# Weights of the second attention read behind the first attention's last scores, half of an output product and a down projection moved there

### What is the reference?

```python
def gqa_mixer(h, hc, p, cos, sin, with_ctx_out):
    k, v, q, g = jnp.split(h @ p["w_in"], cuts, axis=-1)
    ...
    o = sweep_query_blocks(lambda qb: gqa_attend(qb, k_all, v_all), q).reshape(B, S, GQA_WIDTH)
    y = (o * jax.nn.silu(g)) @ p["w_out"]          # 1024 x 1024, the output product
    ...
x = x + gate[:, None, :] * y

def mla_mixer(h, hc, p, cos, sin, with_ctx_out):
    cuts = [MLA_KV_LORA, MLA_CTX_COLS, MLA_CTX_COLS + MLA_Q_LORA]    # 256, 288, 672
    kv_a, k_r, q_a, g = jnp.split(h @ p["w_in"], cuts, axis=-1)      # w_in is 1024 x 1696
    ...
    proj_c = hc @ w_ctx                            # context rows: columns 0 to 288 alone
```

### Which lines change?

The reads of columns 288 to 672 and 672 to 1696 leave `fetch2` and become `fetch3`, which is yielded in turn G-1, behind the last scores and behind the last group's transfers in SyncE's order. The gate's first turn and its multiplication go into turn G-3; the first four of the eight matmuls of each half of the last output product go to turns G-2 and G-1, and `kv` of tile 0 goes to turn G-1, all ahead of the last weighing. The banks of the scores are declared free behind the last exponential at `scores_end` instead of at `attention_end`, and two products get fixed banks. No arithmetic is added or dropped.

```diff
--- before.py
+++ after.py
@@ -3042,6 +3042,8 @@
                 yield ("keys_end",)
             yield from slot
         todo, place = [], 0
+        first, second = ([("lat",) + x for x in m.order(i)] for i in range(2))
+        products = out_slots(NTT - 1)
         for g in range(-1, G + 1):
             if g + 1 < G:
                 n, p, _ = st.pairs[g + 1]
@@ -3049,13 +3051,20 @@
                     starts = list(itertools.accumulate((places(x) for x in range(g, g + 8)), initial=0))
                     todo, place = dealt(window(n), starts[-1] if n + 1 < NTT else 26, starts), 0
                 yield ("score", g + 1)
-            if g == G:
-                yield from gate_turns(NTT - 1)[0]
-                yield ("gTe", NTT - 1, 0)
             if g > 0:
                 yield ("weigh", g - 1)
                 if (g - 1) % 4 == 3:
                     yield ("consume", st.pairs[g - 1][0], (g - 1) // 4 % 2, g - 1)
+            if g == G - 2:
+                for slot in products[:4]:
+                    yield from slot
+            elif g == G - 1:
+                yield ("scores_end", g)
+                yield ("lat", "fetch3")
+                yield from first
+                for slot in products[9:13]:
+                    yield from slot
+                yield gate_turns(NTT - 1)[0][0]
             if g < G:
                 for u in range(places(g)):
                     if g >= 0 and u == 0 and not st.by_transfer(g):
@@ -3063,6 +3072,10 @@
                     if place < len(todo):
                         yield from todo[place]
                     place += 1
+                    if g == G - 3 and u == 3:
+                        yield gate_turns(NTT - 1)[0][1]
+                    elif g == G - 3 and u == 4:
+                        yield ("gTe", NTT - 1, 0)
                     if g + 1 < G and u == exp_at(g, 0):
                         yield ("exp", g + 1, 0)
                     if g + 1 < G and u == exp_at(g, 1):
@@ -3077,24 +3090,19 @@
                     if g + 1 < G and st.by_transfer(g + 1) and u == places(g) - 1:
                         yield ("move_a", g + 1)
         yield ("attention_end", G - 1)
-        first, second = ([("lat",) + x for x in m.order(i)] for i in range(2))
-        products = out_slots(NTT - 1)
-        yield ("gT", NTT - 1, 1)
-        yield from first[:1]
-        yield ("gTe", NTT - 1, 1)
-        for slot in products[:8]:
+        yield from (("gT", NTT - 1, 1), second[0], ("gTe", NTT - 1, 1))
+        for slot in products[4:9]:
             yield from slot
-        yield from first[1:]
-        yield from products[8]
-        yield from second
-        for slot in products[9:]:
+        yield from second[1:]
+        for slot in products[13:]:
             yield from slot
 
+    late_banks = {("gT", NTT - 1, 1): 4, ("o", NTT - 1, 1): 2}
     turns_of_banks, around, own = {False: itertools.cycle((4, 5)), True: itertools.cycle((5, 6))}, [False], {}
 
     def claim(*what):
 
-        own[what] = next(turns_of_banks[around[0]])
+        own[what] = late_banks[what] if what in late_banks else next(turns_of_banks[around[0]])
         return own[what]
 
     def pe_product(kind, n, lhs, w, half, kk, ready):
@@ -3138,10 +3146,11 @@
                 m.t["dead"], m.feed.junk_free = t["mm"], t["q", NTT - 1]
                 m.feed.x_free, m.feed.h_free = feed.x_free, [t["mm"], t["qb"]]
             ahead[0](*x)
+        elif kind == "scores_end":
+            for b in range(5):
+                free[b] = st.t["exp", x[0], 1]
         elif kind == "attention_end":
             around[0] = False
-            for b in range(5):
-                free[b] = st.t["exp", x[0], 1]
             free[7] = st.free7
             m.feed.junk, m.feed.junk_free, m.feed.banks, m.feed.own_banks[2] = m.junk, st.weighed.at, (4, 5), (4, 3)
         elif kind == "keys_end":
@@ -3657,6 +3666,7 @@
             sp.e.dma_start(rope, a["c_rope"].rearrange("(n p) c -> p n c", p=P)[:, :, 128:192]).then_inc(*row_in.up(16))
         elif kind == "fetch2":
             sp.e.dma_start(m.wil[:, :, 0:288], wv[:, :, 0:288]).then_inc(*kv_in.up(16))
+        elif kind == "fetch3":
             sp.e.dma_start(m.wil[:, :, 288:672], wv[:, :, 288:672]).then_inc(*q_in.up(16))
             sp.e.dma_start(m.wig, wv[:, :, 672:1696]).then_inc(*g_in.up(16))
         elif kind == "weights2":
```

### What does the profiler show before the change?

How to read it: one execution, slowest core, us unless ns; L and a number is a source line. 1 busy time by engine, 2 the same in 40 slices (tenths; PEclk the granted TensorE clock), 3 DMA queues, 4 the chain that set the end, 5 groups by cost and what they waited for, 6 DMA issues and landing times.

```text
span 3335.3 us, 54473 instructions
## 1 busy us (share of the span) xinstructions
PE 3205.4 (96%) x22465; PEld 1850.2 (55%) x22465; DVE 1719.3 (52%) x2642; ACT 1058.4 (32%) x1775; POOL 701.5 (21%) x735
## 2 busy tenths in 40 slices
PE   9999999999899998999999999879999999999999
PEld 4566566664433333444555555555546777577764
DVE  3555665554411114725666666742236666566641
ACT  2333433311111113443333333322224444344420
POOL 0322223212100002313433434421021000210000
PEclk9999999999999999999999999989999999999999
DMA  3122111123689989902444333452000000000002
GB/s 124 30 67 71 49 49 64 70 73 127 257 312 375 368 306 385 333 26 61 110 113 113 110 108 108 135 174 90 13 0 14 1 1 15 26 1 1 1 30 72
DMA packets 152397, 365.52 MB, mean 110 GB/s; under 512 B 25446, under 2 KB 67878, under 8 KB 138966
## 3 DMA queue, kind: packets, MB, share of 16 engines
q1 hardware_dynamic: 103072, 273.81, 23.8%
q10 hardware_dynamic: 42166, 63.07, 6.0%
q0 software_dynamic: 6912, 25.17, 2.0%
HBM read 345.67 MB, written 55.10 MB: 120 GB/s over the span
## 4 chain that ended last, share of the span: by engine, by line
PE 83%; DVE 7%; ACT 4%; DMA 2%; issue 2%; SPq 1%; POOL 1%; ACTq 0%; DVEq 0%; POOLq 0%
PE ps L3105 12%; PE ps L467 9%; PE ps L1876 7%; PE ps L3127 5%; PE ps L3862 4%; PE ps L2540 4%; PE ps L2389 4%; PE ps L4158 3%; PE ps L3516 3%; PE ps L1290 3%; PE ps L1896 3%; PE ps L3849 3%; PE ps L3794 2%; PE ps L2344 2%; PE ps L2750 2%
## 5 line engine op out<-in xcount | busy, mean ns | idle before, releaser
L3105 PE MATMUL ps<-sb 128*128 128x512 f32 x960 | 433.5, 599 | 7.7 <-DVE sb L3312 4.8
L467 PE MATMUL ps<-sb 128*128 128x512 f32 x704 | 345.5, 611 | 0.6 <-ACT sb L669 0.6
L3105 PEld LDWEIGHTS ps<-sb 128*128 128x128 f32 x960 | 175.1, 190 | 204.7 <-issue 194.1
L2447 DVE TENSOR_REDUCE sb<-ps 128x2 f32<-128x2560 f32 (+1 forms) x80 | 191.8, 2397 | 173.8 <-PE ps L3127 173.8
L2110 POOL TENSOR_TENSOR sb<-sb 128x1 f32<-128x1 f32 (+3 forms) x114 | 131.9, 1158 | 687.5 <-DVE sb L2106 687.3
L2502 POOL COPY sb<-sb 32x640 f32<-32x640 f32 x256 | 199.9, 781 | 345.4 <-DVE sb L2464 304.0
L2457 ACT ACTIVATE sb<-ps,sb 128x1280 f32<-128x1280 f32 (+1 forms) x160 | 183.5, 1152 | 258.5 <-DVE sb L2447 241.3
L2289 ACT ACTIVATE sb<-ps,sb 128x1280 f32<-128x1280 f32 x128 | 170.0, 1329 | 288.3 <-DVE sb L2373 288.3
L1876 PE MATMUL ps<-sb 128*64 128x512 f32 x1024 | 228.4, 599 | 4.0 <-DMA sb<-in_exp_up 3.0
L2464 DVE STREAM_TRANSPOSE sb<-sb 128x1280 f32<-128x1280 f32 x128 | 187.9, 1494 | 69.4 <-ACT sb L2457 68.5
L3127 PE MATMUL ps<-sb 64*128 64x256 f32 (+1 forms) x832 | 173.1, 546 | 22.9 <-ACT sb L2457 21.3
(11 more groups left out here) (395 smaller groups left out, 4963.4 us busy)
## 6 DMA issues: line engine op xcount, KB each, us to landing
sb<-in_exp_gate SPq DMA_DIRECT2D x65, 1024.0 KB
sb<-in_exp_up SPq DMA_DIRECT2D x65, 1024.0 KB
sb<-in_exp_down SPq DMA_DIRECT2D x65, 1024.0 KB
sb<-sb SPq DMA_DIRECT2D x512, 80.0 KB, 2.4
sb<-in_l_w_mod ACTq DMA_DIRECT2D x12, 2048.0 KB, 16.8
sb<-sb ACTq DMA_DIRECT2D x256, 80.0 KB, 2.5
d_ys<-sb ACTq DMA_DIRECT2D x32, 512.0 KB, 4.2
d_ys<-sb SPq DMA_DIRECT2D x64, 256.0 KB, 6.4
```

What stands on the lines that cost most here:

```text
L467: ins = pe.e.matmul(k.bank(6 + half), wt[i % 2][:, kk, :], xT[:, kk, half_of(half)], start=kk == 0, stop=kk == 7)
L2447: dve.e.tensor_reduce(self.mx[:, i:i + 2], src, AX, ALU.min).then_inc(*self.maxed.up())
L3105: ins = pe.e.matmul(k.bank(b), lhs[:, kk, :], w[:, kk, 512 * half:512 * half + 512], start=kk == 0, stop=kk == 7)
```

### How long did it take before?

| | before |
|---|---|
| median of 3 runs | 3340.65 us |
| profiled execution, its own time | 3336.6 us |
| its span | 3335.3 us |
| TensorE busy | 3205.4 us (96%) |
| VectorE, ScalarE, GpSimd busy | 1719.3, 1058.4, 701.5 us |
| mean DMA rate over the span | 110 GB/s |
| TensorE busy in 2180 to 2190 us | 4.33 of 10 us, granted clock 0.83 |
| TensorE busy in 2210 to 2220, 2220 to 2230, 2230 to 2240 us | 6.65, 6.65, 3.10 of 10 us |
| TensorE busy in each stretch of 20 us from 2250 to 2450 | 20.00 of 20 us, granted clock 1.00 |
| DMA rate in 2170 to 2180 us | 360 GB/s |

### Faster or slower?

New time over old: 0.9933, so faster.

The kernel after the change takes 3318.66 us (median of 6 runs, 3312.42 to 3327.72), against 3341.43 us before (6 runs on the same chip, 3338.45 to 3344.47). The ratio is 0.9933, 95% interval 0.9916 to 0.9951; between the medians lie 22.8 us. The profiled execution took 3312.42 us, its span is 3311.1 us (before: 3335.3 us).

What follows compares the result with a forecast made beforehand. TensorE was taken to bound the kernel, through its idle time in the first attention's last tile. Gains of 6.5 (reads) + 9.9 (tail) - 0.5 (row loads) = 16 us gave 3324.5 us, 8 in 10 between 3317 and 3333 us.

Steps and rivals of the forecast that it cites:

- What bounds the kernel: TensorE bounds the kernel before and after; only its idle time in the last tile of the first attention counts.
- The wait behind the reads: First attention's last tile: a weighing waited 5.67 us behind large reads, then took 4.12 instead of 2.40; gain 6.5 us.
- The 0.9 us kept back: Of 7.4 us at that weighing, only 6.5 us counted, since the small read and the exponentials remain.
- The tail: Around the last weighings: 11.1 us of moved work fills 8.4 us idle, last weighing 1.5 us faster; gain 9.9 us.
- The late read: 5.8 MB issued near 2240 us takes 16 us, at worst 25; mostly lands before tile 2's projection, 24 us after issue.
- the 0.5 us taken off: Deduction of 0.5 us from the gain for row loads behind the late read.
- The strongest way to the other side: Last transfers and row loads share queues with the read, costing its 15 us anew; tile 2 waits; 3346 us; slower: 0.03.

### Why was the prediction right in direction and short by 6 us?

The forecast was 3324.5 us, from a gain of 16 us; measured were 3318.66 us and 22.8 us between the medians. The main causes are two, and each was measured by itself. With the reads of 5.8 MB moved behind the last transfers and nothing else, the kernel took 3330.46 us against 3340.32 us (ratio 0.9965); with the work moved and the reads left early, it took 3328.05 us (0.9974). Both together gave 0.9933: one part took away a wait of 5.67 us for transfers that stood behind the reads, the other filled 7.5 us of waiting at the end of the loop with work that had stood behind it, and the weighings behind these waits ran at a higher granted clock.

**What bounds the kernel: right.** It was said that TensorE bounds both sides and only its idle time in the last tile counts. The gain in the work up to the projection `qa` of tile 2 stayed to the end: matmul for matmul the two traces remain 17.6 us apart from `qa` of tile 2 until 2888 us (18.13 us less the 0.5 us by which the profile after was late at 2170 us).

**The wait behind the reads: right, and a little too small.** It was said that one group's transfers stood behind the large reads, that one weighing therefore waited 5.67 us and then ran at a lower clock (4.12 instead of 2.40 us), and that 6.5 of these 7.4 us would come back. All came back: 7.42 us in the change, 7.46 us in the kernel that only has the reads late. The 0.9 us kept back for the small read and the exponentials was not lost. The small read did hold the transfers, which took 5.7 to 7.3 us where 2.5 us is usual, but TensorE was busy for as long. With the reads put back early in the changed kernel the wait was there again, 5.87 us. That the reads hold up the transfers is shown, and a change of queue for the two large ones brought nothing (ratio 1.000): the other queue's transfers then took 21.3 us instead of 6.6 us, and SyncE's own still 15.5 us, behind a 1.2 MB read that now needed 16.0 us. Before, ScalarE's four took 6.6 us and SyncE's eight, behind the large reads, 15.4 us; after the change the four took 4.4 to 7.3 us. So the large reads cost the other queue's transfers little there, and those in their own queue some 10 us. Whether standing in one queue or sharing the engines' rate costs more is not settled by these runs. The Trainium skill, in "DMA: Bandwidth & Descriptors", section "Queues, rings and completion order", says that each DMA engine works through a ring in its order and takes turns between the queues that have work. The traces agree: the eight transfers behind the large reads in one queue took 15.4 us before, the four in the other queue 6.6 us, and with the large reads in that other queue its four took 21.3 us.

**The tail: right but for a new wait.** It was said that 11.1 us of work would fill 8.4 us of idle time and let the last weighing run in 2.40 us instead of 3.87, 9.9 us in all. Measured are 9.06 us. Both waits (1.61 and 6.82 us) went, and the last weighing took 2.40 us; the step that was missed is a wait of 0.90 us that came up before the projection `kv` of tile 2. VectorE copies the turned rows of that tile (L2217) behind the norms of the tile before, and only half of the output product (3.60 us) is left for TensorE to do meanwhile, where there was a whole one (7.03 us). The wait is 0.89 us with the work moved and the reads early, so it belongs to the moved work. That the shorter product is its reason is read from the traces and was not tested.

**The late read: right that it is hidden; the 0.5 us taken off was not lost.** It landed 17.2 us after its issue (16 us had been reckoned at 360 GB/s, 25 at worst), 5.5 us before its first possible user started. That user had been put 18 us behind the last weighing and started 17.5 us behind it; the rows before give 16 us (27.1 us less the 11.1 us moved), a slip without effect on the time. The strongest way to the other side, that the read costs its time anew among the last transfers and row loads, did not happen: with the reads late and nothing else changed, the wait before the last weighing was 6.63 us, not longer than 6.82 us.

**What the sum lacked: the clock.** The terms for the reads, the tail and the loads make 15.9 us; the same stretch gained 18.13 us. The reads gave 0.9 us more than their term, the tail 0.8 us less, and the 0.5 us taken off was not lost. The largest difference, 1.65 us, is a set of scores behind a wait of 3.35 us, which takes 4.07 us before and 2.42 us after; it had no term. The wait is equal; the granted clock is not (0.83 before and 1.00 after, over the 10 us around it). In the two kernels that have half of the change each, it took 4.1 us as well, so why the clock stayed up here is not known, and one trace of the whole change is no proof that it always does. I had only put the clock into weighings that themselves waited.

**The rest of the 22.8 us is not settled.** The profile after lies another 6.6 us ahead behind `qa` of tile 2, all of it near 2890 us, where the granted clock fell to 0.50 before and stayed at 1.00 after. This fall is not the change's alone: in five profiles of five kernels, the stretch from `qa` of tile 2 to the end took 1062.8 us twice (before, and reads late alone, both with the fall) and 1056.2 or 1056.3 us three times (the change, work moved alone, and reads on the other queue, all without it). The last of these has TensorE's work in the order of before, and no fall. So it comes and goes with the same order of work. The start of the shared stretch also varied from 2170.3 to 2176.6 us over code that is the same in all five. The Trainium skill, in "TensorE: Matmul & The Clock Gate", Part 1, says that the gate looks at the engine's activity in windows that run on by themselves, so that the moment of a change differs between runs of one kernel. The traces agree: the same stage took 1062.8 or 1056.2 us.

Within each kernel the time goes with the mean granted clock of the run. After the change the six runs go from 3312.42 us at 0.993 to 3327.72 us at 0.989; of the 23 runs of the kernel before that were made beside the experiments, the fastest, 3332.71 us, has 0.990 and the slowest, 3346.6 us, 0.985. At an equal 0.990 the two kernels took 3324.34 us (one run) and 3332.71 and 3335.24 us (two runs), some 10 us apart, near the 10.4 us by which idle time fell between the two profiles. The rest of the gain came with a higher clock (mean 0.9913 against 0.9880), of which the stretch up to `qa` of tile 2 shows 4.8 us: 1.72, 1.65 and 1.47 us.

Whether the change also makes falls of the clock rarer elsewhere, which would explain the 4.7 us between 18.1 and 22.8 us, or whether few runs with a spread of 15 us drew it, stays open; the interval of the ratio stands for 16 to 28 us and holds both. A longer comparison of the two kernels was not made.

### What carries over to other kernels?

Small transfers that gate every step of a pipelined loop should not share queue or time with a large read. Put the read behind the last of them if its first user is further off than it takes (here 17.2 us of read, 22.7 us from issue to use). Another queue did not help here, where the transfers are spread over both queues and each weighing needs all of them. Idle time that a chain of engines forces at the end of a loop is filled by independent work of the next stage, and the gain is the idle time plus what the clock had lost (8.4 and 1.5 us here, less a new wait of 0.9 us), not the length of the work moved (11.1 us). Look for what the moved work had been hiding at its old place: there the new wait stood.

### What did the runs show of the hardware?

- A read of 1.2 MB took 6.4 us to land with 5.8 MB behind it in its own queue, 11.4 us with eight small transfers behind it and no large read under way, and 16.0 us with these transfers behind it and the 5.8 MB in the other queue.
- The engines moved 408 GB/s in 2240 to 2250 us with most of the 4 MB read and some loads of rows and none of the small transfers, against 360 GB/s in 2170 to 2180 us before, among the transfers; the 4 MB read took 17.2 instead of 24.6 us.
- The same stage, with the same work in the same order, ran 6.6 us longer in one profile than in another when the granted clock fell to its lower level for some 13 us; the 23 runs of the kernel before on one chip span 13.9 us.
- An idle time of 3.35 us before equal scores was followed by 4.07 to 4.12 us of scores before the change, with the reads late alone, with the work moved alone and with the reads on the other queue, and by 2.42 us after the change. After the change, a shorter idle time of 2.76 us was followed by 4.12 us. The length of a gap alone did not say whether the clock would fall.
